# One discarded dense product on TensorE in every attention unit of 128 queries

**Trace summary.** One profiled execution on the slowest core, in us unless ns is written; L12 is line 12 of the kernel. 1 busy time (PEld: TensorE's weight loads), 2 busy tenths in 40 slices (PEclk: granted clock), 3 DMA queues, 4 the chain that ended last, 5 costly groups with the idle time before them and its releaser, 6 DMA issues.

```text
span 1611.6 us, 23663 instructions
## 1 busy us (share of the span) xinstructions
PE 1559.4 (97%) x8204; PEld 1309.6 (81%) x8204; DVE 1213.9 (75%) x1562; ACT 1009.2 (63%) x1335; POOL 47.6 (3%) x55
## 2 busy tenths in 40 slices
PE   6999999999899989999999999999999999999997
PEld 5966889999886778888888888887887888888886
DVE  6636464554654469889989989889898988998996
ACT  4435354443433357877777777877777786776874
POOL 1050000000013000000000000000000000000000
PEclk9975899999995699999999999999999999999999
DMA  9510145555421089999999999998999998998960
GB/s 302 171 53 1 54 144 180 165 171 177 131 79 53 2 295 359 371 341 341 372 341 343 365 341 341 362 373 312 363 373 317 363 373 309 362 379 305 371 248 27
DMA packets 207593, 416.26 MB, mean 258 GB/s; under 512 B 6497, under 2 KB 63001, under 8 KB 207529
## 3 DMA queue, kind: packets, MB, share of 16 engines
q1 hardware_dynamic: 206544, 412.18, 72.5%
q0 software_dynamic: 432, 1.69, 0.3%
q10 hardware_dynamic: 552, 1.53, 0.3%
HBM read 414.31 MB, written 1.07 MB: 258 GB/s over the span
## 4 chain that ended last, share of the span: by engine, by line
PE 89%; DVE 5%; issue 3%; ACT 2%; DMA 0%; DVEq 0%; SPq 0%; ACTq 0%
PE bank L1151 12%; PE bank L1149 12%; PE bank L1150 12%; PE bank L1176 6%; PE bank L1178 6%; PE bank L1177 6%; PE bank L746 5%; PE bank L744 5%; PE bank L745 5%; PE bank L891 3%; PE bank L857 3%; PE bank L1092 2%; PE bank L874 2%; PE bank L1161 1%; PE bank L966 1%
## 5 line engine op out<-in xcount | busy, mean ns | idle before, releaser
L1735 DVE TENSOR_TENSOR w_lo<-ring,w_hi 128x1024 fp32r<-128x1024 f32 x672 | 797.1, 1222 | 104.4 <-ACT w_hi L1422 92.0
L1422 ACT CAST w_hi<-ring 128x1024 fp32r<-128x1024 f32 x672 | 700.0, 1053 | 211.4 <-PE bank L1151 109.6
L1149 PE MATMUL bank<-w_hi,te_hi 128*128 128x512 f32 x896 | 353.5, 395 | 1.7 <-DVE arena L1782 1.7
L1151 PE MATMUL bank<-w_hi,te_lo 128*128 128x512 f32 x896 | 349.9, 390 | 0.0
L1150 PE MATMUL bank<-w_lo,te_hi 128*128 128x512 f32 x896 | 349.0, 390 | 0.0
L1512 DVE TENSOR_TENSOR t_lo<-ring,t_hi 128x1024 fp32r<-128x1024 f32 (+1 forms) x103 | 121.8, 1202 | 107.6 <-ACT t_hi L1252 107.6
L1151 PEld LDWEIGHTS bank<-w_hi,te_lo 128*128 128x128 f32 x896 | 168.2, 188 | 35.8
L1149 PEld LDWEIGHTS bank<-w_hi,te_hi 128*128 128x128 f32 x896 | 168.3, 188 | 35.7 <-issue 1.8
L1150 PEld LDWEIGHTS bank<-w_lo,te_hi 128*128 128x128 f32 x896 | 168.4, 188 | 34.2
L1176 PE MATMUL bank<-w_hi,hid_hi 128*128 128x512 f32 x448 | 179.8, 401 | 2.3 <-DVE hid_lo L1864 2.3
L1178 PE MATMUL bank<-w_hi,hid_lo 128*128 128x512 f32 x448 | 176.8, 395 | 0.0
(11 more groups left out here) (216 smaller groups left out, 1964.1 us busy)
## 6 DMA issues: line engine op xcount, KB each, us to landing
ring<-in_w_exp_gate SPq DMA_DIRECT2D x112, 1024.0 KB, 6.6
ring<-in_w_exp_up SPq DMA_DIRECT2D x112, 1024.0 KB, 7.0
ring<-in_w_exp_down SPq DMA_DIRECT2D x112, 1024.0 KB, 6.7
ring<-in_w_in SPq DMA_DIRECT2D x14, 1024.0 KB, 8.8
ring<-in_w_ffn_gate SPq DMA_DIRECT2D x11, 1024.0 KB, 5.4
ring<-in_w_ffn_up SPq DMA_DIRECT2D x11, 1024.0 KB, 5.4
ring<-in_w_out SPq DMA_DIRECT2D x8, 1024.0 KB, 5.3
ring<-in_w_ffn_down SPq DMA_DIRECT2D x8, 1024.0 KB, 5.1
```

Source lines behind the costliest of these rows:

```text
L1149: pe.matmul(o[:, :], te_hi[:, k, :], hi[:, cols], start=k == 0, stop=False)
L1151: ins = pe.matmul(o[:, :], te_lo[:, k, :], hi[:, cols], start=False, stop=k == KT - 1)
L1422: nc.scalar.copy(w_hi[:, n % SLOTS, :], unit_weights(n)).then_inc(unit_rounded, 1)
L1735: V.tensor_tensor(w_lo[:, n % SLOTS, :], unit_weights(n), w_hi[:, n % SLOTS, :].bitcast(F32), ALU.subtract).then_inc(unit_split, 1)
```

**Starting point.**

- time, median of 3 runs: 1614.05 us (1613.82 to 1614.76)
- span of the profiled execution: 1611.6 us
- TensorE matmul busy: 1559.4 us, 97% of the span
- VectorE busy, ScalarE busy: 1213.9 us (75%), 1009.2 us (63%)
- share of the chain that ended last that is TensorE: 89%
- mean granted TensorE clock: 0.950
- granted clock by fortieths of the span (tenths): `9975899999995699999999999999999999999999`
- granted clock 170 to 172, 172 to 174, 174 to 176 us: 0.50, 0.65, 1.00

**Reference program.**

```python
# group A, per head
s = jnp.einsum('bnqhgd,bnkhd->bnhgqk', qb, kb).astype(jnp.float32) * (HEAD_DIM ** -0.5)
s = s + bias[None, None].astype(jnp.float32)
p = jax.nn.softmax(jnp.concatenate([s, sink], axis=-1), axis=-1)[..., :-1]
o = jnp.einsum('bnhgqk,bnkhd->bnqhgd', p.astype(v.dtype), vb)
# group B, per head
p = jax.nn.softmax(s, axis=-1)
a = p[:, :, 0] - lam * p[:, :, 1]
outs.append(jnp.einsum('bhqk,bkhd->bqhd', a.astype(v.dtype), vv))
```

**Change tried.**

`output_of` issues one more product ahead of the transposes where the unit has more than 16 queries. It multiplies the identity by 272 columns of `k_dup` and writes columns 0 to 271 of the PSUM bank that the transposes of this unit then write. It comes after the wait for the bank and before the wait for the probabilities. Its result is not read. There are 24 such units in each layer, 48 products in all.

```diff
@@ -863,6 +863,9 @@
                 kts = key_tiles(g, qt)
                 key = ("pt", l, u)
                 o = open_job(key)
+                if nq > N_META:
+
+                    pe.matmul(o[:, 0:T], ident, k_dup[:, 0, :], start=True, stop=True)
                 if g == "A":
                     pe.wait_ge(exp_ready, SCORE_NO[l, u, 0] + 1)
                 else:
```

**Predicted.** TensorE, at its granted clock, was taken to bound both attention loops. A full clock gives 66 us, less 27 for the 48 products and about 11 for late clock and waits: 28 us gained, 1586 us, range 1572 to 1662 us.

**Outcome.** Change in run time: +1.3%.

| | before | changed |
|---|---|---|
| time, median | 1613.93 us (4 runs, 1613.56 to 1614.76) | 1633.72 us (4 runs, 1625.55 to 1643.5) |
| ratio | | 1.0126, 95% interval 1.0084 to 1.0167 |
| span of the profiled execution | 1611.6 us | 1623.5 us |
| its mean granted clock | 0.950 | 0.963 |

The kernel became slower, by 1.3%, although TensorE was granted a higher clock, and its executions now lie up to 18 us apart. The profiled execution of the changed kernel is its fastest one: what its trace shows explains 12 us of the loss, and the rest belongs to the spread, which is taken up further down.

A forecast was written before the change was run, and what follows sets the result against it.

The forecast's parts named there:

- The bound: In both attention loops TensorE is the bound, busy 6.00 of 6 us, with VectorE and ScalarE in about 2.
- The price of a product: In both attention loops, one new product costs 0.56 us at full clock, 1.12 us at half; all 48 cost 27 or 54.
- the clock in layer 0: Layer 0 attention loop: one product per unit holds 1.00 or raises the clock after its fall at 98 us; somewhat likelier than not.
- The 66 us that a full clock was to give back: Both attention loops: full clock throughout some 133 us of low stretches could give back at most about 66 us.
- The gain in layer 1: Layer 1 attention loop: holding the clock there gives 30 us less 13 us for its new products.
- the two stretches up to 133 us: Low-clock stretches from about 98 to 173 us and from 488 to 549 us, some 133 us in all.
- if only layer 1 holds: Case: layer 1's 30 less 13 us is outweighed by 27 us in layer 0; about 1624 us, no separate chance given.

**Why the prediction was wrong.**

The forecast was 1586 us, faster with a chance of 0.55. Measured were 1633.72 us, slower, inside the range. The main cause is that the 24 new products of layer 0 came after the clock had fallen to 0.50 and did not raise it: they cost 21.4 us there, more than the 10.9 us that the products of layer 1 gained by keeping the clock at 1.00.

A unit is the work of one head on one tile of queries. Each layer has 24 units of 128 queries, which got the new product; layer 0 has 12 more, of the 16 meta tokens, which did not.

- **The bound was right.** TensorE set the pace of both loops: it is busy for 68 of 68.3 us in layer 1 before, and the loops' lengths followed its clock and its work. VectorE's and ScalarE's busy times in the loops hardly moved (42.2 to 43.9 us and 33.9 to 34.4 us in layer 0).
- **The price of a product was right.** 0.56 us at full clock and 1.12 us at half were forecast; 0.56 and 1.07 us were measured from start to start.
- **The step that failed was the clock in layer 0.** The prediction took it as likelier than not that one product per unit "holds the clock, or raises it in layer 0", two different things taken as one. The clock fell at about 99.7 us, behind the small units of the meta tokens and 0.8 us ahead of the first new product, as it had in the kernel before. After that 48 us of uninterrupted matmuls with a product in each unit did not raise it. The 66 us that a full clock was to give back held some 36 us for layer 0; instead its 24 products ran mostly at 0.50, cost 1.07 us each and bought almost nothing, and that loop grew from 81.5 to 102.9 us. With the product in layer 1 alone the profiled execution took 1603.8 us against 1625.6 us with both, and against 1614 us before.
- **That the level at entry matters was shown from the other side.** With the product left out of the first 8 units of 128 queries of each layer, layer 1 also met its first product at 0.50, and the later 16 units, which had run at 1.00, stayed low: they took 61.6 us instead of 35.1, with one product each in both kernels. A product cut to 16 columns did not hold the clock in layer 1 either, and the kernel took 1635.3 us.
- **The gain in layer 1 was there but over-sized.** 30 us less 13 were forecast, 10.9 were measured. The term halved the whole stretch at 0.50 (and added the two stretches up to 133 us where 75 and 61 make 136). A unit of 256 key columns needs 2.22 us with the product at 1.00, so about 2.22 - 0.56 = 1.66 us without it, where 2.90 us halved would be 1.45: a unit at 1.00 does not take half of what it takes at 0.50. The forecast had set 1.48 us, a unit of 144 key columns, beside the 2.90 us of a unit with 256.
- **The case that came true had been priced,** as "if only layer 1 holds", at about 1624 us. The profiled execution took 1625.55 us, with the errors of the two layers nearly cancelling (27 forecast and 21.4 measured in layer 0, 17 and 10.9 in layer 1). It should have been the likeliest case: the trace of before already showed the clock falling just before the place of the first new product, and 0.50 kept through some 70 us in which TensorE hardly idled.
- **The spread was not foreseen.** Holding was treated as yes or no. With one product per unit it is neither: with the product in every unit, those of the meta tokens too, the clock still fell in one trace at 112 us, behind products 2.04 and 2.39 us apart, while layer 1 of the changed kernel held it with products 2.04 to 2.33 us apart in its first units. With it in layer 1 alone, seven of ten executions took 1603 to 1618 us, and three took 1638 to 1639 us with a mean clock of 0.943 or 0.944 in place of 0.967; the mean of the ten was 1615.7 us, no gain on the kernel before. The changed kernel's own eight executions took 1625 to 1664 us, slower as the mean clock was lower (0.963 to 0.937), which puts its median 8 us above its profiled execution. What decides in which execution the clock is lost stays open.

The Trainium skill, in "TensorE: Matmul & The Clock Gate", section "The HAM clock gate (the "warmup" mystery)", says that the throttled clock is the default and that activity releases it, by how busy TensorE has been recently. The runs agree that the work issued matters: with a product of 272 columns in each unit layer 1 stayed at 1.00, with one of 16 columns it did not. The section "HAM oscillation" of that page of the Trainium skill ties the fall to gaps in which TensorE idles. Here the traces differ: with the product in every unit the clock fell at 112 us although TensorE was busy for 6.00 of 6 us on both sides of the fall, and in the changed kernel it stayed at 0.50 from 100 to 148 us with TensorE busy throughout. The measurement decides: in these loops a TensorE that was busy all the time by the profile did not keep the clock.

**What to carry to other kernels.**

In these runs one discarded product per unit paid only where the clock was already high, and there in seven of ten executions. Put it where the trace shows a high clock about to be lost, not where it is low. Beginning it before the small work that loses the clock carried 1.00 past that work in the one trace taken, but only two of four executions ended below the kernel before. Price it at both levels, and price the case in which it changes nothing. Look at several executions, since a clock that is only just held makes a kernel whose times scatter by more than the gain.

**What the runs showed that was not expected.**

- The clock depends on its own past. Equal units with one product each ran at 1.00 when entered at 1.00 and at 0.50 when entered at 0.50 (35.1 against 61.6 us for the last 16 units of layer 1).
- Two products per unit at half clock, 1.98 us of each 4.9 us, left it at 0.50 for about 40 us. Then it rose, and later in the loop a second time, both times where the units of the first 128 real tokens gave way to those of the second. With one product per unit it rose at other places (about 142 and 150 us), and in layer 1 with its first eight products left out not at all (0.50 from 514 to 576 us). What sets the moment stays open.
- A 32-bit product with 128x128 weights cost 0.44 us at half clock with only 16 columns, against 1.07 us with 272.
